# One matmul of 512 columns for the high weights over high and low activations in an MLP

### What is the reference?

```python
def sqrelu_mlp(h, w1, w2):
    a = jax.nn.relu(h @ w1)
    return (a * a) @ w2

# in first_block, w1 is 1024 x 4096, w2 is 4096 x 1024, h has 256 rows
hx2 = modulate(rms_norm(x, norm2_g[l]), sh2, sc2)
x = x + g2 * sqrelu_mlp(hx2, w_mlp1[l], w_mlp2[l])
```

### Which lines change?

High and low activations lie side by side for each feature block, so that one matmul of 512 columns takes the high weights over both. A second matmul of 256 columns adds low weights by high activations to the high half of the bank. The bank then holds two sums of 256 columns, so each `m1` step fills two banks, and the halves are added on the way out: VectorE copies one half to SBUF and adds the other; relu and square both move to ScalarE, which works in SBUF. In `m2` two multiply-adds into X take the place of one.

```diff
-        H = region(16, 8, 256)
-        HH = region(8, 8, 256)
+        HP = [region(kb, 8, 2, 256) for kb in (16, 8)]
+        HH, H = ([v[:, :, n, :] for v in HP] for n in range(2))
...
-        A = region(32, 32, 256)
-        AH = region(68, 32, 256)
+        AP = region(32, 32, 2, 256)
+        AH, A = AP[:, :, 0, :], AP[:, :, 1, :]
...
+            def pass2(b, wv, k, at_col, y, first, last):
+
+                hi, lo = both(wv, ALL, k, at_col)
+                e.matmul(b[:, :], hi, half(flat(y)), start=first, stop=False)
+                return e.matmul(b[:, 256:512], lo, half(y[:, 0, :]), start=False, stop=last)
+
             for s in range(16):
-                by_h(("m1", s), "h_lo")
+                x = ("m1", s)
+                wv = weight2(x, 8)
+                for j in range(2):
+                    key = ("m1", s, j)
+                    b = take(key)
+                    for k in range(8):
+                        pe.wait_ge(*at("h_lo", k))
+                        z = pass2(b, wv, k, slice(j * 128, (j + 1) * 128), HP[0][:, k, :, :], k == 0, k == 7)
+                    z.then_inc(*(eat(x, key) if j else fin(key)))
...
-                z = dot(b[:, 0:256], three((both(wv, ALL, k), [half(v[:, 16 * (s % 2) + k, :]) for v in (AH, A)])
-                                           for k in range(16)), s % 2 == 0, s % 2 == 1)
+                for k in range(16):
+                    n = 16 * (s % 2) + k
+                    z = pass2(b, wv, k, ALL, AP[:, n, :, :], n == 0, n == 31)
...
                 cut(26 + s)
-                ac.wait_ge(*full(("m1", s)))
-                act(A[:, 2 * s:2 * s + 2, :], two_blocks(("m1", s)), ACT.Relu).then_inc(*mark("relu", s))
-                ac.wait_ge(*emptied(("m1", s)))
-                act(half(AH[:, 2 * s:2 * s + 2, :]), A[:, 2 * s:2 * s + 2, :], ACT.Copy).then_inc(*mark("a_hi", s))
+                av = A[:, 2 * s:2 * s + 2, :]
+                ac.wait_ge(*emptied(("m1", s, 1)))
+                act(av, av, ACT.Relu).then_inc(*mark("relu", s))
+                ac.wait_ge(*now("relu"))
+                act(av, av, ACT.Square).then_inc(*mark("relu", ("sq", s)))
+                ac.wait_ge(*now("relu"))
+                act(half(AH[:, 2 * s:2 * s + 2, :]), av, ACT.Copy).then_inc(*mark("a_hi", s))
...
                 av = A[:, 2 * s:2 * s + 2, :]
-                dv.wait_ge(*at("relu", s))
-                tt(av, av, two_blocks(("m1", s)), MUL).then_inc(*out_of(("m1", s)))
+                for j in range(2):
+                    b = bank(("m1", s, j))
+                    dv.wait_ge(*full(("m1", s, j)))
+                    e.tensor_copy(av[:, j, :], b[:, 0:256]).then_inc(*mark("a_sum", ("half", s, j)))
+                    dv.wait_ge(*now("a_sum"))
+                    tt(av[:, j, :], b[:, 256:512], av[:, j, :], ADD).then_inc(*out_of(("m1", s, j)))
                 dv.wait_ge(*at("a_hi", s))
                 tt(half(av), av, hi32(AH[:, 2 * s:2 * s + 2, :]), SUB).then_inc(*mark("a_lo", s))
...
-                    stt(X[:, c, :], bank(key)[:, 0:256], mod[:, 40 + c, 0:1], X[:, c, :], MUL, ADD).then_inc(*out_of(key))
+                    for j in range(2):
+                        stt(X[:, c, :], bank(key)[:, j * 256:(j + 1) * 256], mod[:, 40 + c, 0:1], X[:, c, :], MUL,
+                            ADD).then_inc(*out_of(key))
+                        dv.wait_ge(*emptied(key, j + 1))
```

More of the change, by code:

```diff
@@ L761, in by_h @@
                                 three([(both(wv, ALL, k, slice(j * 128, (j + 1) * 128)),
-                                        (half(HH[:, k, :]), half(H[:, k, :])))]), k == 0, k == 7)
+                                        (half(HH[1][:, k, :]), half(H[1][:, k, :])))]), k == 0, k == 7)
                 z.then_inc(*eat(x, x))
+            def pass2(b, wv, k, at_col, y, first, last):
+                hi, lo = both(wv, ALL, k, at_col)
+                e.matmul(b[:, :], hi, half(flat(y)), start=first, stop=False)
+                return e.matmul(b[:, 256:512], lo, half(y[:, 0, :]), start=False, stop=last)
             for s in range(16):
-                by_h(("m1", s), "h_lo")
+                x = ("m1", s)
[7 more added lines that the diff above has]
+                    z.then_inc(*(eat(x, key) if j else fin(key)))
             nb = take("x2_sq")
@@ L1305, in scalar @@
                     act(SQ1[:, c, :], X[:, c, :], ACT.Square).then_inc(*mark("sq1", c))
-                    act(H[:, c, :], X[:, c, :], ACT.Copy, scale=gs2[:, c:c + 1]).then_inc(*mark("xg", c))
+                    act(H[0][:, c, :], X[:, c, :], ACT.Copy, scale=gs2[:, c:c + 1]).then_inc(*mark("xg", c))
             def high(k, bias, lo):
+                n = int(lo == "h2_lo")
                 ac.wait_ge(*at("h_dve", (lo, k)))
-                act(half(HH[:, k, :]), H[:, k, :], ACT.Identity, bias=bias).then_inc(*mark("h_act", (lo, k)))
+                act(half(HH[n][:, k, :]), H[n][:, k, :], ACT.Identity, bias=bias).then_inc(*mark("h_act", (lo, k)))
             root("x1_sq", RS2, None)
@@ L1329, in scalar @@
                     act(SQ3[:, c, :], X[:, c, :], ACT.Square).then_inc(*mark("sq3", c))
-                    act(H[:, c, :], X[:, c, :], ACT.Copy, scale=pk("nmix")[:, c:c + 1]).then_inc(*mark("xg2", c))
+                    act(H[1][:, c, :], X[:, c, :], ACT.Copy, scale=pk("nmix")[:, c:c + 1]).then_inc(*mark("xg2", c))
             root("x2_sq", RS2, None)
@@ L1792, in scaled @@
                         dv.wait_ge(*at(scaled_in, k))
-                        tt(H[:, k, :], H[:, k, :], rs, MUL).then_inc(*mark("h_dve", (lo, k)))
+                        tt(H[n][:, k, :], H[n][:, k, :], rs, MUL).then_inc(*mark("h_dve", (lo, k)))
                     if k >= 1:
-                        x, h = H[:, k - 1, :], hi32(HH[:, k - 1, :])
+                        x, h = H[n][:, k - 1, :], hi32(HH[n][:, k - 1, :])
                         dv.wait_ge(*at("h_act", (lo, k - 1)))
```

### What did one profiled run look like?

How to read it: one execution, slowest core, us unless ns; L and a number is a source line. 1 busy time by engine, 2 the same in 40 slices (tenths; PEclk the granted TensorE clock), 3 DMA queues, 4 the chain that set the end, 5 groups by cost and what they waited for, 6 DMA issues and landing times.

```text
span 1295.9 us, 16874 instructions
## 1 busy us (share of the span) xinstructions
PE 1070.4 (83%) x7326; PEld 768.0 (59%) x7326; DVE 493.9 (38%) x815; ACT 341.0 (26%) x570; POOL 204.7 (16%) x123
## 2 busy tenths in 40 slices
PE   6799999969999999986999998896766675566665
PEld 4499777768899999976798977731111120011112
DVE  3463223383666442768788733510000000000003
ACT  2422333424545433464251520310000000000001
POOL 0362443451000003444400002000000000000000
PEclk9899999989899999987899988897677777878778
DMA  8723466534345455431000025599999999999994
GB/s 334 287 76 121 182 250 261 218 130 181 128 170 191 178 180 170 158 127 67 34 34 1 1 98 227 199 418 421 421 422 421 421 422 421 422 422 421 421 422 195
DMA packets 43273, 313.29 MB, mean 242 GB/s; under 512 B 4800, under 2 KB 5056, under 8 KB 5568
## 3 DMA queue, kind: packets, MB, share of 16 engines
q1 hardware_dynamic: 42912, 310.91, 60.4%
q10 hardware_dynamic: 288, 1.31, 0.3%
HBM read 311.15 MB, written 1.05 MB: 241 GB/s over the span
## 4 chain that ended last, share of the span: by engine, by line
PE 51%; DMA 30%; DVE 11%; ACT 3%; issue 2%; SPq 1%; POOL 1%; DVEq 0%; ACTq 0%; POOLq 0%
PE bank L504 42%; DMA ring<-w_gu 10%; DMA arena<-w_ed 8%; DMA arena<-w_gu 7%; PE bank L520 4%; DVE arena L1594 3%; PE bank L508 2%; DMA packt<-w_ed 2%; DMA ring<-w_ed 2%; DVE arena L1586 2%; ACT arena L1177 2%; PE bank L671 1%; SPq L2439 1%; PE bank L543 1%; DVE half L1586 1%
## 5 line engine op out<-in xcount | busy, mean ns | idle before, releaser
L504 PE MATMUL bank<-half 128*128 128x256 f32 x3328 | 421.2, 289 | 24.9 <-DVE half L1586 13.5
L504 PEld LDWEIGHTS bank<-half 128*128 128x128 f32 x3328 | 414.0, 197 | 36.3 <-issue 18.7
L1177 ACT ACTIVATE arena<-bank 128x256 f32<-128x256 f32 (+2 forms) x262 | 108.6, 461 | 608.6 <-PE bank L508 349.1
L520 PE MATMUL bank<-arena 128*32 128x512 f32 x968 | 158.2, 749 | 86.2 <-DMA arena<-w_gu 55.7
L504 PE MATMUL bank<-arena 128*128 128x128 f32 (+5 forms) x1248 | 182.5, 313 | 12.6 <-ACT arena L1177 5.8
L504 PEld LDWEIGHTS bank<-arena 128*128 128x128 f32 (+2 forms) x1248 | 156.0, 198 | 47.0 <-ACT arena L1177 19.2
L2213 POOL TENSOR_TENSOR half<-ring,half 128x2048 fp32r<-128x2048 f32 x25 | 115.5, 4622 | 317.9 <-ACT half L1177 317.9
L1177 ACT ACTIVATE half<-ring 128x2048 fp32r<-128x2048 f32 x66 | 125.7, 1908 | 94.1 <-PE bank L504 46.8
L520 PEld LDWEIGHTS bank<-arena 128*32 128x32 f32 x968 | 24.2, 121 | 203.4 <-DMA arena<-w_gu 119.4
L1586 DVE TENSOR_TENSOR half<-ring,half 128x2048 fp32r<-128x2048 f32 x41 | 94.2, 2301 | 73.3 <-ACT half L1177 73.3
L520 PE MATMUL bank<-ring,arena 128*32 128x512 f32 x592 | 93.2, 731 | 33.5 <-DMA ring<-w_gu 25.4
(11 more groups left out here) (130 smaller groups left out, 661.6 us busy)
## 6 DMA issues: line engine op xcount, KB each, us to landing
arena<-w_gu SPq DMA_DIRECT2D x80, 1024.0 KB, 26.7
arena<-w_ed SPq DMA_DIRECT2D x40, 1024.0 KB, 27.0
ring<-w_gu SPq DMA_DIRECT2D x35, 1024.0 KB, 26.8
ring<-w_m SPq DMA_DIRECT2D x32, 1024.0 KB, 4.8
ring<-w_ada SPq DMA_DIRECT2D x23, 1024.0 KB, 6.3
ring<-w_win SPq DMA_DIRECT2D x18, 1024.0 KB, 4.8
ring<-w_ed SPq DMA_DIRECT2D x16, 1024.0 KB, 27.3
ring<-w_gate SPq DMA_DIRECT2D x8, 1024.0 KB, 5.0
```

The lines of the kernel that those rows point to most:

```text
L504: x = e.matmul(dst, l, r, start=start and j == 0, stop=stop and j == last)
L520: x = e.matmul(b[32 * q:32 * q + 32, :], left[q], wv[:, q, :], start=(k == 0), stop=(k == 7), tile_position=(0, 32 * q))
L1177: return e.activation(dst, src, func, bias=bias, scale=scale)
```

### What were the times without the change?

| | |
|---|---|
| median of 3 runs | 1295.49 us (1294.34 to 1296.96) |
| time of the profiled execution | 1297.69 us |
| its span | 1295.9 us |
| PE / weight load / DVE / ACT / POOL busy, share of the span | 83% / 59% / 38% / 26% / 16% |
| granted TensorE clock, mean | 0.884 |
| chain that ended last | PE 51%, DMA 30%, DVE 11%, ACT 3% |

### Faster or slower?

Slower: a run takes 2.0% more time than it did.

The changed kernel takes 1322.92 us (median of 4, 1321.04 to 1326.63) against 1296.09 us (median of 4, measured with it): ratio 1.0205, 95% interval 1.0182 to 1.0228, so 24 to 30 us slower.

The account below looks back on a forecast made before the run. The prediction took the VectorE-ScalarE chain to bound the first product and TensorE the second. 33 - 1.2 - 3 + 0.5 = 29 us of loss gave 1324 us, between 1314 and 1332.

Parts of the forecast that it names:

- The ring holds the weights: First product: the VectorE-ScalarE chain includes the cut for step s+2, so TensorE starves for weights; 33 us over 15 periods.
- The size of the ring: First product: the chain through VectorE and ScalarE takes 7.94 us a step, 2.2 above TensorE's step.
- The end of the ring: Second product's odd step: last low activations come 4.6 us after the last sums, before 5.76; 1.2 us back.
- The saving in TensorE: Matmul issue: some 13 ns of fixed part saved for each of 512 triples, 3 us in the second product.
- The second product gives 3 us back: Second product: TensorE bound, it saves 3 us; a second multiply-add at its end costs 0.5.
- The strongest other way: First product: banks and two-step lead hide the chain, only the issue saving stays, 1289 us; faster given 0.04.
- The stages behind absorb nothing: Stages behind the products begin later and absorb none of the 29 us, as long expert loads wait for their room.

### Why was the prediction right?

The forecast was 1324 us; it took 1322.92. The main cause of the outcome: the new way out of PSUM made a ring of VectorE and ScalarE instructions longer than TensorE's step, 7.71 us against 5.76, and TensorE waited for weights at that pace in the first product. With only the low-weight subtraction moved behind the sums in VectorE's program, same instructions, same banks, same matmuls, the kernel took 1290.29 us, and the first product's step was 5.65 us.

- *The ring holds the weights.* Right. Before, multiply, high part, high weights and low weights followed one another with 0.28 us to spare. The change put two copies and two adds in place of the multiply, and a relu and a square between them and the high part; the relu had stood ahead of the multiply, where TensorE set its time. Since the low weights for step s+2 stand ahead of the sums of step s in VectorE's program, and ScalarE takes the next high weights only behind its high part, every link waits for the one before. With the square left out the step went from 7.71 to 7.04 us, just the 0.67 us from its start to the next instruction, and the kernel took 1312.00 us.
- *The size of the ring.* The forecast was 7.94 us, 0.23 too long. The two copies and two adds were put at 1.85 us and took 1.70, as the second copy starts 0.08 us before the first add ends; the low weights took 2.21 and not 2.27, since the next copy starts 0.08 us before their end, and the other links 0.02 less together. Over 15 periods that is 3.5 us too much loss. The end of the ring was right: the last low activations were put 4.6 us behind the start of the last sums, and TensorE started on them 4.52 us behind it.
- *The saving in TensorE.* The fixed part of a matmul was put at 13 ns. In the second product a pair of 512 and 256 columns takes 0.346 us against 0.360 for three of 256, so 14 ns are saved. The rows, each matmul with a weight load of its own, show the 13 ns (120 less 106.7, and 346 less 320 for two). The Trainium skill, "TensorE: Matmul & The Clock Gate", section "Wait — 56ns, not 53.3ns?", gives about 2.5 ns a matmul at 2.4 GHz. The two differ, and the measurement decides.
- *The second product gives 3 us back.* Right alone, wrong in company. With only the second product changed the kernel took 1291.82 us against 1295.16, and its MLP was 2.6 us shorter up to the last multiply-adds. In the changed kernel TensorE first stood 6.25 us for the last low activations, and then ran at a granted clock of 0.58 over the next 5.9 us: the pairs took 0.64 us, which is 768 columns at 1.2 GHz, the lower of its two levels. Seven of them cost about 2 us, most of the gain. This cost was not in the forecast; it and the 3.5 us too much in the ring have opposite signs, so part of the closeness of 1324 to 1322.92 us is luck.
- *The strongest other way*, that banks and the two-step lead hide the ring and 1289 us come out, failed: a lead of two steps is used up, and after that TensorE starts a step some 0.06 us behind its low weights, every 7.7 us. But 1289 us was close to what the same matmuls give once the ring is broken, 1290.29 us.
- *The stages behind absorb nothing.* Right: in the traces the MLP grew by 27.6 us up to its last multiply-add, what follows took 779.2 us before and 779.0 after, and the median grew by 26.8.

The dips of the clock inside the first product (0.89 in the stretch from 395 to 411 us) cost nothing that the runs show: a step with a dip took 7.69 us and waited 0.26 us for the next low weights, the step after it at full clock 7.72 and 1.80. With the order of VectorE's program changed alone there was no such dip (1.00 from 335 to 420 us).

### What carries over to other kernels?

Before adding instructions to an eviction, add up the closed chain through the in-order programs of the engines that do it, from one step's first instruction to the next one's, and compare that with the bottleneck engine's step; busy shares tell nothing of it: from 335 to 420 us in the first product VectorE was busy 58% and ScalarE 48% of the time (49.72 and 40.94 of 85 us), and both were busier (66.04 and 55.31) when the ring was broken and TensorE never waited. Where an engine does both the preparation of a later step and the eviction of this one, place the preparation where the engine would else wait for its partner: moving one call was worth 30.9 us of the MLP here. A gap that repeats on TensorE need not mean too few buffers: here the same banks gave no gap once one engine's program had another order. The Trainium skill, "Perfetto Trace Analysis", section "Optimization Strategy", offers missing SBUF or PSUM space as a possible reading of such bubbles. In this kernel it was not that.

### What had not been expected of the hardware

At the lower clock no fixed part of a matmul shows: a pair took 0.64 us, just its 768 columns at 1.2 GHz, while at 2.4 GHz it took 0.346 us for 320 ns of columns. The Trainium skill, "TensorE: Matmul & The Clock Gate", section "Wait — 56ns, not 53.3ns?", says the same of the matmuls measured there, and the trace agrees. At full clock the pair of matmuls took 0.353 us in the first product and 0.346 in the second, so the first product's step fell only from 5.76 to 5.65 us; why was not tried and stays open.
